# Output-bank lag products, jointly made turn tables and reordered loads in the state space stage of an eight-core trunk

**Trace summary.** One profiled execution on the slowest core, in us unless ns is written; L12 is line 12 of the kernel. 1 busy time (PEld: TensorE's weight loads), 2 busy tenths in 40 slices (PEclk: granted clock), 3 DMA queues, 4 the chain that ended last, 5 costly groups with the idle time before them and its releaser, 6 DMA issues.

```text
span 439.8 us, 7128 instructions; the slowest of 8 cores (427.7 to 439.8 us)
## 1 busy us (share of the span) xinstructions
PE 368.0 (84%) x2942; PEld 302.0 (69%) x2942; DVE 147.5 (34%) x406; ACT 91.1 (21%) x279; POOL 103.0 (23%) x120
## 2 busy tenths in 40 slices
PE   1714366986877998999999999999999599899993
PEld 1514256985867998999999999999959223334332
DVE  6791075694546402133222222000034502212004
ACT  2669342331210013121000000011101501000000
POOL 2796994999670000000000000000000000000000
PEclk9956566898866799999999999999999779999996
DMA  7849976445553319999999999999799249999500
GB/s 184 292 122 312 332 238 130 107 98 110 105 120 74 69 14 296 332 333 343 342 343 320 341 346 331 333 345 377 242 296 349 97 147 324 315 337 364 235 0 24
DMA packets 35136, 103.55 MB, mean 235 GB/s; under 512 B 11808, under 2 KB 22176, under 8 KB 24352
## 3 DMA queue, kind: packets, MB, share of 16 engines
q1 hardware_dynamic: 33664, 92.62, 66.6%
q10 hardware_dynamic: 1440, 10.49, 7.4%
HBM read 101.26 MB, written 1.84 MB: 234 GB/s over the span
## 4 chain that ended last, share of the span: by engine, by line
PE 72%; DMA 8%; DVE 8%; issue 6%; ACT 3%; SPq 2%; DVEq 0%
PE banks L1170 36%; PE banks L1186 16%; PE banks L1059 5%; PE banks L1093 3%; DMA k_dram<-k_lag 2%; PE banks L1098 2%; DMA u_flat<-in_steps 2%; SPq L354 2%; PE banks L1208 2%; PE banks L1113 2%; PE banks L1076 1%; DMA k_toep<-k_dram 1%; DMA glu_in<-y_dram 1%; DMA y_dram<-y_act 1%; DVE inject L852 1%
## 5 line engine op out<-in xcount | busy, mean ns | idle before, releaser
L1170 PE MATMUL banks<-x_in,ring 128*128 128x144 f32 x448 | 56.1, 286 | 0.0
L1170 PEld LDWEIGHTS banks<-x_in,ring 128*128 128x128 f32 x448 | 55.2, 190 | 1.0 <-issue 1.0
L506 POOL TENSOR_TENSOR residual<-residual,vecs 128x512 f32<-128x512 f32 x1 | 1.0, 1043 | 191.2 <-ACT square L646 191.2
L1059 PE MATMUL banks<-u_flat,inject 128*64 128x96 f32 x512 | 33.7, 312 | 14.1 <-issue 9.4
L1059 PEld LDWEIGHTS banks<-u_flat,inject 128*64 128x64 f32 x512 | 32.2, 188 | 16.5 <-issue 16.4
L1170 PE MATMUL banks<-x_in,more 128*128 128x144 f32 x320 | 39.5, 286 | 0.0
L1170 PEld LDWEIGHTS banks<-x_in,more 128*128 128x128 f32 x320 | 39.3, 190 | 0.0
L1170 PE MATMUL banks<-a_in,more 128*128 128x144 f32 x256 | 31.5, 286 | 0.0
L1170 PEld LDWEIGHTS banks<-a_in,more 128*128 128x128 f32 x256 | 31.4, 190 | 0.0
L1093 PE MATMUL banks<-state,read 128*128 128x114 f32 x128 | 25.6, 330 | 5.2 <-DMA k_toep<-k_dram 3.7
L1187 PE MATMUL banks<-ring,x_in 128*64 128x512 f32 x56 | 25.0, 595 | 0.0
(11 more groups left out here) (278 smaller groups left out, 600.9 us busy)
## 6 DMA issues: line engine op xcount, KB each, us to landing
ring<-in_weights SPq DMA_DIRECT2D x38, 1024.0 KB, 18.9
more<-in_weights SPq DMA_DIRECT2D x36, 1024.0 KB, 13.9
ring<-in_weights ACTq DMA_DIRECT2D x10, 1024.0 KB, 19.9
b_rows<-in_b_rows SPq DMA_DIRECT2D x8, 512.0 KB, 4.9
k_toep<-k_dram SPq DMA_DIRECT2D x64, 64.0 KB, 2.8
u_flat<-in_steps SPq DMA_DIRECT2D x4, 544.0 KB, 9.6
k_dram<-k_lag SPq DMA_DIRECT2D x8, 120.0 KB, 4.0
residual<-in_residual SPq DMA_DIRECT2D x1, 576.0 KB, 12.8
```

Source lines behind the costliest of these rows:

```text
L1059: ins = nc.tensor.matmul(wide(banks[j * STATE:(j + 1) * STATE, 2 + 2 * (b % 2) + i], r_ * CS), inject[:, b % 2, 2 * i + part, r_, j * STAT ...
L1170: ins = nc.tensor.matmul(bank(n, cols), w, source(k), start=k == 0, stop=k == count - 1)
```

**Old kernel.**

- timed runs: 448.57 and 488.61 us, median 468.59 us
- profiled execution, its own time: 441.62 us
- its span, slowest core: 439.8 us (cores 427.7 to 439.8)
- granted TensorE clock, mean of cores: 0.893 to 0.907
- busy: PE, DVE, ACT, POOL: 368.0, 147.5, 91.1, 103.0 us
- chain that ended last: PE 72%, DMA 8%, DVE 8%, issue 6%
- last outputs of the state space stage: L1093/L1098 from 156.8 to 160.3 us
- first of the long unbroken product run (L1170): 168.78 us

**Reference program.**

```python
lam_bar = jnp.exp(lam * dt)
b_bar = ((lam_bar - 1.0) / lam)[..., None] * b_mat
bu = jnp.einsum('blgp,gnp->blgn', u, b_bar)
_, states = lax.associative_scan(_linear_recurrence_combine, (a_seq, bu), axis=1)
y = jnp.real(jnp.einsum('blgn,gpn->blgp', states, c_mat))
y = y + d_skip.reshape(SSM_GROUPS, SSM_GROUP) * u
g = jax.nn.gelu(y.reshape(bsz, length, D_MODEL))
return (g @ w_glu_a) * jax.nn.sigmoid(g @ w_glu_b)
# then: SwiGLU, chunk-windowed attention with sinks, SwiGLU, RMSNorm; all float32
```

**Modification.** Lag products get a quarter of banks 6 and 7, beside the outputs, instead of bank 1. Sines and cosines are taken of one, 8 and 64 steps' angles together, and the fine and coarse turn tables are raised to powers in one set of operations. `c_pair` and `c_cross` are loaded in their final form rather than copied. `nat` is made after the first injection, `b_rows` is loaded one batch earlier, the residual after the second batch's lag copies, and the first ten weight chunks are issued bit by bit within the stage.

```diff
+        def lag_bank(b):
+            return banks[:, 6 + (b + 1) % 2, 3 * P:4 * P]
...
             load_b_rows(0)
+            sp.dma_start(c_pair[:], c_in[:, 0]).then_inc(c_loaded, 16)
+            sp.dma_start(c_cross[:], c_in[:, 1]).then_inc(c_loaded, 16)
...
+            load_b_rows(2)
             place_lags(0)
-            load_b_rows(2)
+            load_b_rows(3)
             place_lags(1)
+            sp.dma_start(residual[:], residual_in).then_inc(residual_loaded, 16)
             for b in range(BATCHES):
-                if b + 3 < BATCHES:
-                    load_b_rows(b + 3)
+                if b + 4 < BATCHES:
+                    load_b_rows(b + 4)
                 if b + 2 < BATCHES:
                     place_lags(b + 2)
                 move_outputs(b)
...
-            turn_powers(fine, lam_t[:, LAM_NAMES.index("turn_re"):, :], fine_made)
-            turn_powers(coarse, fine[:, :, :, TA], coarse_made)
+            step(nc.gpsimd.tensor_copy(turn_pow[:, :, 1], trig[:, :, 1:]))
+            k = 1
+            while k < TA:
+                s = [P, k, 2 * PAIRS]
+                flat = turn_pow[:].rearrange("p i k s r -> p i k (s r)")
+                part = turn_pow_t[:].rearrange("p i k s r -> p i k (s r)")[:, :, 0:k]
+                a_re, a_im = (flat[:, i, 1:k + 1] for i in range(2))
+                top_re, top_im = (flat[:, i, k:k + 1].to_broadcast(s) for i in range(2))
+                re, im = (flat[:, i, k + 1:2 * k + 1] for i in range(2))
+                TT(re, a_re, top_re, ALU.mult)
+                TT(part[:, 0], a_im, top_im, ALU.mult)
...
-            nc.scalar.activation(col["sin"][:], col["angle"][:], ACT.Sin)
-            nc.scalar.activation(col["cos"][:], col["abs_angle"][:], ACT.Sin).then_inc(trig_ready, 1)
+            nc.scalar.activation(trig[:, 1], angle[:, 0], ACT.Sin)
+            nc.scalar.activation(trig[:, 0], angle[:, 2], ACT.Sin).then_inc(trig_ready, 1)
...
-            act.wait_ge(bc_loaded, 48)
-            nc.scalar.copy(c_pair[:, :, 0], c_nat[:, 0])
-            nc.scalar.copy(c_cross[:, :, 1], c_nat[:, 0])
-            nc.scalar.mul(c_pair[:, :, 1], c_nat[:, 1], -1.0)
-            nc.scalar.mul(c_cross[:, :, 0], c_nat[:, 1], -1.0).then_inc(c_copied, 1)
...
-            for i in range(FIRST_SLOTS):
-                nc.scalar.dma_start(slot(i).rearrange("p t n -> p (t n)"), weights[i]).then_inc(loaded[i], 16)
...
+            side(0)
+            spread_power(1)
+            act.wait_ge(c_loaded, 32)
             read_starts(0)
             place_bbar(0)
...
             gain_steps(3)
+            load_weights(0, 1)
             lags(1)
+            load_weights(1, 1)
             for b in range(BATCHES):
...
                 gelu(b)
                 if b + 2 < BATCHES - 1:
                     lags(b + 2)
+                if b < 4:
+                    load_weights(2 + 2 * b, 2)
...
             make_injection(0)
             norm_steps(0)
+            dve.wait_ge(bc_loaded, 32)
+            w_re, w_im = (r[k].unsqueeze(2).to_broadcast([P, PAIRS, GROUP]) for k in ("w_re", "w_im"))
+            TT(b_re_im, nat["b_re"][:], w_im, ALU.mult)
...
             def lags(b):
-                pe.wait_ge(inject_ready, b + 1)
+                if b >= 3:
+                    pe.wait_ge(gelu_ready, b - 2)
                 pe.wait_ge(read_ready, b + 1)
...
             power_rows(0)
             additions(0)
+            power_rows(1)
             lags(0)
-            power_rows(1)
```

More of the change, by code:

```diff
@@ L55 @@
 PI_BELOW = 3.1415925
-LAM_NAMES = ("w_re", "w_im", "decay", "turn_re", "turn_im")
+LAM_NAMES = ("w_re", "w_im", "decay")
+ANGLES = (1.0, float(T), float(T * TA))
 HEADS, KV_HEADS, HD = 16, 4, 64
@@ L147, in trunk @@
         coarse_pair = sb("coarse_pair", [P, 2, PAIRS, 2, TA], scope=s5)
-        coarse = sb("coarse", [P, 2, PAIRS, TA + 1], scope=s5)
+        turn_top = sb("turn_top", [P, 2, PAIRS], scope=s5)
         rstd_steps = sb("rstd_steps", [P, C], scope=s5)
@@ L168, in trunk @@
         pow_t = sb("pow_t", [P, 2, T, PAIRS], scope=prep)
-        turn_pow_t = sb("turn_pow_t", [P, 2, 4, PAIRS], scope=prep)
-        fine = sb("fine", [P, 2, PAIRS, TA + 1], scope=prep)
-        c_nat = sb("c_nat", [P, 2, PAIRS, GROUP], scope=prep)
+        turn_pow = sb("turn_pow", [P, 2, TA + 1, 2, PAIRS], scope=prep)
+        turn_pow_t = sb("turn_pow_t", [P, 2, 4, 2, PAIRS], scope=prep)
+        angle = sb("angle", [P, 4, len(ANGLES), PAIRS], scope=prep)
+        trig = sb("trig", [P, 2, len(ANGLES), PAIRS], scope=prep)
         lam = sb("lam", [P, 3, PAIRS], scope=prep)
         col = {k: sb("col_" + k, [P, PAIRS], scope=prep) for k in (
-            "dt_log2", "dt", "decay_arg", "whole", "part", "poly", "angle", "turns", "abs_angle", "sin", "cos", "mag", "t0", "t1", "t2", "t3", "t4", "lr1", "square_re", "square_im", "both")}
+            "dt_log2", "dt", "decay_arg", "whole", "part", "poly", "mag", "t0", "t1", "t2", "t3", "t4", "lr1")}
         power_of_two = sb("power_of_two", [P, PAIRS], I32, scope=prep)
@@ L233, in trunk @@
         squared, sq_summed, u_ready = sem("squared"), sem("sq_summed"), sem("u_ready")
-        c_copied, powers_ready, fine_ready, coarse_ready = sem("c_copied"), sem("powers_ready"), sem("fine_ready"), sem("coarse_ready")
+        c_loaded, powers_ready, turn_tables_ready, residual_loaded = sem("c_loaded"), sem("powers_ready"), sem("turn_tables_ready"), sem("residual_loaded")
         nat_ready, bbar_placed, d_ready, rows_cleared = sem("nat_ready"), sem("bbar_placed"), sem("d_ready"), sem("rows_cleared")
@@ L253, in trunk @@
             sem("tok_scaled"), sem("down_copied"), sem("turned"), sem("silu_ready"), sem("act_ready"))
-        q_bias_ready, powr_made, fine_made, coarse_made = sem("q_bias_ready"), sem("powr_made"), sem("fine_made"), sem("coarse_made")
+        q_bias_ready, powr_made, turn_pow_made = sem("q_bias_ready"), sem("powr_made"), sem("turn_pow_made")
         block = ctx.enter_context(nc.Block())
@@ L283, in trunk @@
         FFN1_USED = 2 * KB
-        b_re_im, b_im_im = (t[:].rearrange(names)[:, 0:PAIRS * GROUP].rearrange("p (r q) -> p r q", q=GROUP)
-                            for t, names in ((turn_t, "p r i a f -> p (r i a f)"), (read_t, "p r i s q -> p (r i s q)")))
+        b_re_im, b_im_im = (t.rearrange(names)[:, 0:PAIRS * GROUP].rearrange("p (r q) -> p r q", q=GROUP)
+                            for t, names in ((inject[:, 1, 2], "p r n -> p (r n)"), (inject[:, 1, 3], "p r n -> p (r n)")))
         def wide_cols(own):
@@ L336, in _ @@
             sp.dma_start(nat["b_im"][:], b_in[:, 1]).then_inc(bc_loaded, 16)
-            sp.dma_start(c_nat[:], c_in).then_inc(bc_loaded, 16)
             load_b_rows(0)
+            sp.dma_start(c_pair[:], c_in[:, 0]).then_inc(c_loaded, 16)
+            sp.dma_start(c_cross[:], c_in[:, 1]).then_inc(c_loaded, 16)
             sp.dma_start(skip[:], skip_in).then_inc(rest_loaded, 16)
@@ L342, in _ @@
             load_b_rows(1)
-            sp.dma_start(residual[:], residual_in).then_inc(rest_loaded, 16)
             def place_lags(b):
@@ L405, in _ @@
             TT, TS = nc.gpsimd.tensor_tensor, nc.gpsimd.tensor_scalar
-            r = {k: v[:] for k, v in col.items()}
-            turn_re, turn_im = (lam_t[:, LAM_NAMES.index(k)] for k in ("turn_re", "turn_im"))
             def turns(b):
@@ L422, in turns @@
                 TT(grid, grid, cross.rearrange("p n a f -> p n (a f)"), ALU.add).then_inc(turn_ready, 1)
[L424 to L447, removed]
             def reads(b):
@@ L473, in _ @@
             nc.gpsimd.memset(turn[:, :, :, 1, GAP + 1:], 0.0).then_inc(rows_cleared, 1)
+            nc.gpsimd.memset(turn_pow[:, 0, 0], 1.0)
+            nc.gpsimd.memset(turn_pow[:, 1, 0], 0.0)
             pool.wait_ge(trig_ready, 1)
[L476 to L484, removed]
@@ L485, in _ @@
-            TT(turn_re, r["square_re"], r["square_im"], ALU.subtract)
-            step(TT(turn_im, r["both"], r["both"], ALU.add))
-            turn_powers(fine, lam_t[:, LAM_NAMES.index("turn_re"):, :], fine_made)
-            turn_powers(coarse, fine[:, :, :, TA], coarse_made)
-            pool.wait_ge(nat_ready, 1)
-            pool.wait_ge(fine_ready, 1)
-            pool.wait_ge(coarse_ready, 1)
+            step(nc.gpsimd.tensor_copy(turn_pow[:, :, 1], trig[:, :, 1:]))
+            k = 1
@@ new lines, in _ @@
+            while k < TA:
[7 more added lines that the diff above has]
+                TT(part[:, 0], a_im, top_im, ALU.mult)
+                TT(im, a_re, top_im, ALU.mult)
+                step(TT(part[:, 1], a_im, top_re, ALU.mult))
+                TT(re, re, part[:, 0], ALU.subtract)
+                ins = TT(im, im, part[:, 1], ALU.add)
+                if 2 * k < TA:
+                    step(ins)
+                else:
+                    ins.then_inc(turn_pow_made, 1)
+                k *= 2
@@ L493, in _ @@
+            pool.wait_ge(turn_tables_ready, 1)
             turns(0)
-            pool.wait_ge(c_copied, 1)
```

(104 more changed lines are left out.)

**Estimate beforehand.** The state space stage, where TensorE mostly waits, was taken to set the start of TensorE's long product run. 16 + 6 - 4 = 18 us off the profiled 441.6 gave 424; timed runs lie slightly higher, so 427 us, range 414 to 446.

**Effect.** Run time went up by 2.2%.

| | before | after |
|---|---|---|
| median of the timed runs | 443.55 us | 453.43 us |
| ratio of the comparable runs | | 1.0224, 95% interval 1.0181 to 1.0267: slower; whether by 2% or more stays unclear |
| profiled execution, its own time | 441.62 us | 451.75 us |
| span, slowest core | 439.8 us | 450.0 us |
| first outputs of batch 0 (L1093, after L1089) | 69.84 us | 58.07 us |

A forecast was written before the change was run, and what follows sets the result against it.

The forecast's parts named there:

- the weights in the loop: Loop over batches: eight of ten weight chunks, two a batch, land beside lag and output stores; 1 us over four batches, 4 lost.
- the start: Everything before the first outputs: first grid and lag product some 11 us earlier, plus a faster first lag store; together 16 us.
- The powers made together: GpSimd's turn powers at the start: about 18 operations of 0.3 to 0.7 us, estimated 10 us, done near 24.
- In the stage TensorE mostly waits: State space stage: TensorE waits first for batch 0's read tables, then for SyncE's queue; no size of its own.
- The first lag product: Start: ScalarE's table copies end near 29.5 us, so the first grid and this product, before at 49.9, come some 11 us earlier.
- The first lag store: Start: took 8.8 us beside the weight loads; with those issued later, taken as 4 us.
- SyncE's loop of 12.4 us a batch: Loop over batches: nearly all SyncE's own issues and the landings it waits for; the change leaves them.
- The injection off the path: Loop: injection stops waiting, lag products no longer wait for it; last outputs follow their Toeplitz copy, 6 us gained.
- The rival: Five batches' lag stores take 8.8 us, not 4: 442 to 448 us; no own chance, within 2% 0.12, over 2% slower 0.04.

**Why the prediction was wrong.**

The forecast was 427 us, with 18 us taken off the profiled 441.6; the kernel became slower (453.43 against 443.55 us, ratio 1.0224, interval 1.0181 to 1.0267). The main cause is the place of the first ten weight chunks (1 MB each). They were moved from an early block to places between the small transfers of the loop over the batches, two just ahead of the first outputs and eight within the loop. There they share the DMA engines with small transfers that SyncE's queue issues and then waits for, one after another. With the chunks put back early and all else of the change kept, the kernel took 435.7 us in its profiled run and, timed again, 0.9857 of the time before (0.9783 to 0.9931); with the chunks' move alone made on the kernel before, it took 461.1 instead of 441.1 us (1.0443, 1.0402 to 1.0484). The loss shows from both sides: 16 us in the changed kernel (451.75 less 435.72), 20 us in the old one.

On the slowest cores the profiled time came out 28 us above the forecast sum of 424: 22 us from the weights in the loop (26 instead of 4), 4 us from the start (11.8 gained instead of 16), and 2 us from smaller differences.

- **The powers made together, an estimate of 10 us and done near 24 us: right.** They ran from 12.7 to 22.5 us. But ScalarE's copies of the tables ended at 32.3 us, not at 29.5: it reached them at 28.1, after the power rows, whose source VectorE had ready only at 24.9 (five of its six 128-column operations took 0.8 us beside GpSimd's of 0.7 to 0.85 us, and 0.3 to 0.4 before, beside shorter ones), and five of them took 0.6 to 1.1 us each. The grid started 7.9 us earlier, not 11.
- **In the stage TensorE mostly waits, later for SyncE's queue: not so in the loop.** Before, TensorE was busy for 76.9 of the loop's 89.6 us; it waited 11.1 us for the injection and 3.7 for the Toeplitz copies.
- **The first lag product, forecast 11 us earlier: it came 5.6 us earlier** (44.3 against 49.9 us). The scaling of `b` by the input weights, put behind the first injection, fell beside GpSimd's grids and read tables and took 9.9 us instead of 4.9; the skip diagonal behind it was done only at 44.2 us, with the read table at 44.0.
- **The first lag store, taken as 4 us without the weights beside it: 1.7 us, against 8.8.** Together the first outputs came 11.8 us earlier; 16 were forecast.
- **SyncE's loop of 12.4 us a batch left as it was: wrong as soon as the weights are in it.** Between two `b_rows` issues it was 23.6 us at its worst. Without the weights in the loop it nearly held: 12.6 to 13.6 us in the kernel with the chunks early.
- **The injection off the path, 6 us at the end: about right.** TensorE's 11.1 us of waits for it in the loop are gone. With the chunks early the loop took 84.2 us against 89.6 before, 5.4 less (9 less on the median core). No run separates the injection's part from that of the other bank for the lag products.
- **The weights in the loop, priced at 1 us a batch, 4 in all: the step that failed.** They cost 26 us in the changed kernel's loop (110.2 us, and 84.2 with the chunks early) and 22 us in the old one's (111.9 against 89.6). Of that, 8.6 and 6.3 us came back through earlier first outputs. The forecast gave no working for the 1 us. Each batch has a lag store, eight Toeplitz copies and an output store in a row. SyncE's queue waits for both stores and TensorE for the copies, and these transfers land late when 1 or 2 MB are in flight. The second to fourth lag store took 8.2, 7.7 and 12.8 us instead of the 5.7, 1.7 and 4.1 of before, the Toeplitz copies once 8.9 us, an output store 11.3 us instead of 3, and TensorE waited 30.1 us in the loop for Toeplitz copies, against 3.7 before and 7.7 with the chunks early. A mean DMA busy share of 0.46 over the loop before hides this: after, it was 0.69 over the loop, but 0.98 during the 12.8 us of the fourth lag store. The other two chunks, issued just ahead of the second store, had no term in the sum at all; with 1/16 of the weights' bytes that store took 2.6 to 4.1 us over the eight cores, and with all of them 8.2 to 9.2. Halving the bursts and spreading them over all eight batches was no better (1.0342 of before, 1.0271 to 1.0413): the loop was hardly shorter, on the core read every output store took 3.5 to 5.8 us instead of 1.6 to 3.3, and the stretch behind the last outputs grew from 10.2 to 15.0 us on the median core.
- **The rival, that the stores land like the first one of before, 8.8 us, and the time is 442 to 448 us: the right mechanism, with too low a chance (it had at most the 0.16 outside "faster") and too low a price,** since it counted the lag stores and hardly the Toeplitz copies, and took the start's full 16 us for granted.

The row that should have decided was in the trace before: a 120 KB store beside weight loads took 8.8 us, and the seven later ones 1.7 to 5.7. The forecast took that row as a gain for the first store and charged the others with it only in the rival.

The page "DMA: Bandwidth & Descriptors" of the Trainium skill says, in "Issuing engines are not separate DMA queues", that DMAs from ScalarE's and SyncE's queues run on the same 16 engines and interleave, whichever engine started them. The trace agrees: weights on ScalarE's queue delayed stores on SyncE's, 4 us becoming 7.7 to 12.8.

The rival of the experiments was SyncE's own order, with the residual and an earlier `b_rows` load in front of the lag stores. It is not the main cause: with the chunks early and that order kept, the third and fourth lag store took 2.4 to 5.4 us over the eight cores, against 5.7 to 14.4 us with the chunks in the loop. The residual put back early changed nothing (1.0224 both ways). What stays open is a smaller share: with the weights cut to 1/16, one store right behind the residual and `b_rows` and one right behind `b_rows` still took 6.8 and 6.5 us, and the `b_rows` order alone was not tried.

**What to carry to other kernels.**

Where the pace is set by small transfers that are waited for one after another, a mean busy share under one half (0.46 in this loop) does not say that a bulk load is free. Price a bulk load there by the slowest small transfer that the trace shows beside such loads, times every transfer that is waited for while it runs. A bulk load that is needed later belongs where few wait for a small one: here, issued early, the ten chunks held up mainly one store, for 8.7 us. And when a diff bundles a reorder of loads with real savings, cost each alone, since here they had opposite signs: +4.4% for the reorder by itself on the old kernel, -1.4% for all the rest.

**What the runs showed of the hardware.**

VectorE operations with two operands in SBUF went in step with GpSimd's while both worked. VectorE's timeline of the kernel after:

```profile
37.19 2.29 DVE L852 TENSOR_TENSOR nat_b_re<-nat_b_re,inject 128x512 f32<-128x512 f32 x1
39.41 2.40 DVE L853 TENSOR_TENSOR nat_b_im<-nat_b_im,inject 128x512 f32<-128x512 f32 x1
41.74 2.43 DVE L858 TENSOR_TENSOR d_lag<-skip,consts 128x128 f32<-128x128 f32 x1
```

and GpSimd's in the same time:

```profile
36.57 2.37 POOL L442 TENSOR_TENSOR read<-c_pair,power_re 128x1024 f32<-128x1024 f32 x1
38.90 2.37 POOL L443 TENSOR_TENSOR read_t<-c_cross,power_im 128x1024 f32<-128x1024 f32 x1
41.35 2.67 POOL L445 TENSOR_TENSOR read<-read,read_t 128x1024 f32<-128x1024 f32 x1
```

Each of these VectorE operations ends 0.2 to 0.5 us after a GpSimd one ends. 512 columns took 2.3 to 2.4 us; before, beside GpSimd operations of 0.5 to 0.9 us, they took 0.8 to 0.95, and in the kernel after 0.69 us just before GpSimd's grids began (at 31.93 us). Even 128 columns took 2.43 us, against 0.56 before. The page "SBUF — State Buffer" of the Trainium skill, section "SBUF: two separate sides", describes this: a VectorE operation with two SBUF inputs and a GpSimd operation that reads SBUF take one shared port pair in turns, each for its whole instruction. The trace agrees.

Here a stall cost TensorE twice. After an 11.6 us wait for the Toeplitz copies in the kernel after, the outputs of a batch ran with state products of 1.18 us; those of the next batch, without a wait in between, with 0.68 us:

```profile
78.74 1.20 PE L1089 MATMUL banks<-state,read 128*128 128x114 f32 x4 [11.58 <-DMA k_toep<-k_dram]
...
83.88 1.18 PE L1089 MATMUL banks<-state,read 128*128 128x114 f32 x4
...
95.07 0.68 PE L1089 MATMUL banks<-state,read 128*128 128x114 f32 x4
```

One batch's outputs took 6.9 us (78.74 to 85.59), at a granted clock of 0.50 of full speed, its lower level of 1.2 GHz; the next batch's took 3.5 us (92.47 to 95.96) at 1.00, its upper level of 2.4 GHz. Ahead of the first TensorE had stood idle from 67.2 to 78.7 us; ahead of the second it had worked without a pause from 78.7 us on. Over the loop the granted clock was 0.73, against 0.79 in the loop before.
